# Regrouping the work of an expert layer: second-half gates applied by tile halves, selections broken up, a third sparse pair early, closing norms block by block

**Trace summary.** One profiled execution on the slowest core, in us unless ns is written; L12 is line 12 of the kernel. 1 busy time (PEld: TensorE's weight loads), 2 busy tenths in 40 slices (PEclk: granted clock), 3 DMA queues, 4 the chain that ended last, 5 costly groups with the idle time before them and its releaser, 6 DMA issues.

```text
span 3137.0 us, 29378 instructions
## 1 busy us (share of the span) xinstructions
PE 2660.9 (85%) x10878; PEld 1890.7 (60%) x10878; DVE 1662.4 (53%) x3084; ACT 830.0 (26%) x1992; POOL 933.8 (30%) x440
## 2 busy tenths in 40 slices
PE   7988898889997677887974999499897886999877
PEld 6868687578874444554652333398542445887765
DVE  1875422238877777767678766600353633455112
ACT  3123122132235531111111111221354402343121
POOL 6714376311111112222221222327001024444342
PEclk9989699999998898998987999799698898999989
DMA  3210042118876678998998999232101001222211
GB/s 130 92 53 15 1 137 85 54 46 307 277 248 227 215 256 351 407 370 356 417 364 318 374 407 415 94 113 95 44 1 41 1 31 50 96 104 97 94 67 61
DMA packets 101646, 541.81 MB, mean 173 GB/s; under 512 B 11232, under 2 KB 11872, under 8 KB 56704
## 3 DMA queue, kind: packets, MB, share of 16 engines
q1 hardware_dynamic: 64640, 271.48, 23.7%
q0 software_dynamic: 36864, 268.45, 22.2%
HBM read 529.40 MB, written 10.49 MB: 172 GB/s over the span
## 4 chain that ended last, share of the span: by engine, by line
PE 50%; DVE 21%; DMA 19%; issue 5%; ACT 5%; POOL 0%; DVEq 0%; ACTq 0%; SPq 0%; POOLq 0%
PE psum L551 10%; PE psum L552 10%; PE psum L553 10%; DMA ring<-in_expert_uv,area 10%; DMA area<-in_expert_uv,area 6%; PE psum L928 5%; DVE H L2054 3%; DMA ring<-in_expert_ut 2%; PE psum L1048 2%; PE psum L1059 2%; PE psum L1174 2%; DVE ring L2046 1%; ACT area L1457 1%; PE psum L1054 1%; DVE area L2107 1%
## 5 line engine op out<-in xcount | busy, mean ns | idle before, releaser
L928 PE MATMUL psum<-XT,ring 128*128 128x256 f32 x2048 | 467.0, 386 | 79.7 <-ACT area L1449 71.6
L584 POOL TENSOR_TENSOR ring_rounded<-ring,ring_rounded 128x2048 fp32r<-128x2048 f32 (+3 forms) x97 | 436.7, 4502 | 319.7 <-ACT ring_rounded L590 315.4
L940 PE MATMUL psum<-ring,area 128*128 128x512 f32 x1024 | 470.2, 604 | 67.5 <-DVE area L2107 40.3
L928 PEld LDWEIGHTS psum<-XT,ring 128*128 128x128 f32 x2048 | 393.9, 193 | 170.7 <-issue 108.4
L580 POOL TENSOR_TENSOR ring_rounded<-ring,vec 128x2048 fp32r<-128x2048 f32 x55 | 201.2, 3659 | 659.6 <-DMA ring<-in_stream 646.8
L940 PEld LDWEIGHTS psum<-ring,area 128*128 128x128 f32 x1024 | 189.1, 191 | 314.1 <-issue 230.4
L552 PE MATMUL psum<-area_rounded,ring_rounded 128*128 128x512 f32 (+2 forms) x968 | 373.8, 386 | 0.0
L551 PE MATMUL psum<-XT_rounded,ring_rounded 128*128 128x512 f32 (+1 forms) x904 | 357.7, 396 | 17.1 <-DVE area_rounded L603 10.3
L553 PE MATMUL psum<-XT_rounded,ring_rounded 128*128 128x512 f32 (+1 forms) x904 | 354.5, 392 | 0.0
L2409 POOL DMA_INDIRECT ring<-in_expert_uv,area x154 | 155.7, 1011 | 655.7 <-DVE H L2054 513.5
L2046 DVE CUSTOM_DVE_ANT_0 ring<-ring,area 128x1024 f32<-128x1024 f32 x154 | 188.3, 1223 | 143.4 <-DMA ring<-in_expert_uv,area 143.3
(11 more groups left out here) (390 smaller groups left out, 3788.8 us busy)
## 6 DMA issues: line engine op xcount, KB each, us to landing
ring<-in_stream SPq DMA_DIRECT2D x90, 1024.0 KB, 4.8
ring<-in_expert_ut SPq DMA_DIRECT2D x128, 512.0 KB, 7.1
ring<-in_expert_uv SPq DMA_DIRECT2D x128, 512.0 KB, 8.8
kept_gates<-area SPq DMA_DIRECT2D x32, 256.0 KB, 3.3
area<-kept_gates SPq DMA_DIRECT2D x32, 256.0 KB, 3.6
ring<-in_stream SPq DMA_DIRECT2D x4, 2048.0 KB, 7.9
ring<-in_stream SPq DMA_DIRECT2D x7, 512.0 KB, 3.4
ring<-in_expert_uv,area POOLq DMA_INDIRECT x154, 8.6
```

Of the source, the lines that this page charges most:

```text
L584: pool.tensor_tensor(low, raw, high.bitcast(F32), ALU.subtract).then_inc(S("weights_split"), 1)
L928: ins = pe.matmul(bank[:, 0:TD], DU[:, i % DS, c, :], XD[:, c, :], start=(c == 0), stop=(c == KC - 1))
L940: ins = pe.matmul(psum[2 * b + k][:], GD[:, i % HALF_I, b * P:(b + 1) * P], DV[:, i % DS, k * 512:(k + 1) * 512], start=(i == 0), stop=(i ...
```

**Old kernel.**

| | us |
|---|---|
| median of 3 runs | 3142.62 (3138.49 to 3147.8) |
| the profiled execution's own time | 3138.83 |
| its span | 3137.0 |
| mean granted TensorE clock | 0.911 |
| TensorE busy (matmul) | 2660.9 (85%) |
| VectorE busy | 1662.4 (53%) |
| ScalarE busy | 830.0 (26%) |
| GpSimd busy | 933.8 (30%) |

**Task.**

```python
s_top, i_top = lax.top_k(scores, 16)                       # per half: 128 keys
cand = s_top[..., 0, :, None] + s_top[..., 1, None, :]     # 16 x 16 sums
best, pos = lax.top_k(cand, 16)                            # 16 experts a head, 8 heads: 128 a token
gates = jax.nn.softmax(best, axis=-1)
u = expert_u[it]; v = expert_v[it]                         # rows of 1024
act = gelu(einsum("td,ted->te", xt, u))
h = h + einsum("te,ted->td", gates * act, v)
h = rms_norm(h, norm_final)                                # "final" in the kernel
...
h2 = _rmsnorm(x, g_pre_mix); proj = h2 @ w_in              # "pre", then w2_q0, w2_q1, ...
```

**Change tried.** Five things are moved. (1) The order of the pairs: two sparse pairs (heads 2 and 3, and 4 and 5, of block 0) now lie in the first phase, so that it has eleven pairs; pairs 1 to 9 carry four steps each instead of three, pairs 0 and 10 carry none (36 steps instead of 27), and the gate build carries 32 instead of 34. (2) The five later pairs no longer run as one piece: each has six places at which one tile's share of VectorE work is done, and ScalarE's exponentials for the pair come after the steps of the third of those tiles. (3) The stored gates are kept as two quarters of the tiles (256 values a partition and group for each), loaded two groups at a time and multiplied in at fixed tiles: those of tiles 64 to 95 during the first 64 rounds, those of tiles 96 to 127 during the down tiles that follow. (4) The final and the pre norm run block by block in the order 0, 2, 3, 1, and the stage barrier stands behind both instead of between them. (5) The weights w2_q0 are loaded earlier and are split by ScalarE and VectorE; GpSimd starts to split the next ones only when both norms are done.

```diff
-PAIR_STEPS = 3
-PAIRS = ([("sparse", 0, 0)] + [("dense", b, 2 * n) for b in range(2) for n in range(PH // 2)]
-         + [("sparse", 0, 2)] + [("sparse", 0, 4), ("sparse", 0, 6)] + [("sparse", 1, 2 * n) for n in range(PH // 2)])
-STEPS_START = 9 * PAIR_STEPS
-STEPS_FIRST = 34
+FIRST_FILLS = (0, 2, 4, 5)
+FILLS_AHEAD = 2
+LATER_FILLS = (0, 1, 2, 3, 4, 5)
+PAIRS = ([("sparse", 0, 0)] + [("dense", 0, 2 * n) for n in range(PH // 2)] + [("sparse", 0, 2)]
+         + [("dense", 1, 2 * n) for n in range(PH // 2)] + [("sparse", 0, 4)] + [("sparse", 0, 6)] + [("sparse", 1, 2 * n) for n in range(PH // 2)])
+STEPS_START = 9 * len(FIRST_FILLS)
+def pairs_for(q):
+    return (1, 6)[q // (2 * TOPK)] if q < 4 * TOPK else 9 + q // (2 * TOPK)
+STEPS_FIRST = 32
+QUARTER = HALF_I // 2
+def applies_at(i):
+    first = [n for n in range(GROUPS // 2) if HALF_I // 2 + 1 + 3 * n // 2 == i]
+    second = [n for n in range(GROUPS // 2, GROUPS) if HALF_I + 4 + n - GROUPS // 2 == i]
+    return first + second
+def loads_at(i):
+    applied = {n: j for j in range(NKEY) for n in applies_at(j)}
+    return [n for n in range(STORED, GROUPS) if applied[n - STORED] + 5 == i]
...
-        share = [(15 * min(k, HALF_I) + 8 * max(k - HALF_I, 0)) * free // (23 * HALF_I) for k in (i, i + 1)]
-        n = share[1] - share[0]
+        share = (16 * min(i + 1, HALF_I) + 8 * max(i + 1 - HALF_I, 0)) * free // (24 * HALF_I)
+        ready = min(2 * TOPK * (pair - 8 - (i < pair_end)), STEPS_TOTAL) if pair < 16 or i < pair_end else STEPS_TOTAL
+        n = max(min(base + share - at, ready - at, 3), 0)
...
-                if i % HALF_I == 0:
-                    pe.wait_ge(S("gates_applied"), GROUPS * (i // HALF_I + 1))
+                if i in (0, HALF_I, HALF_I + QUARTER):
+                    pe.wait_ge(S("gates_applied"), GROUPS if i == 0 else GROUPS + (i - QUARTER) * GROUPS // HALF_I)
...
-                if i in PAIR_AT:
-                    pair_steps_act(PAIR_AT[i], [])
                 for _ in range(*TILE_STEPS[i]):
                     sparse_act()
-            act_norm(act, "final", ...)
+                if i - 2 in PAIR_AT:
+                    pair_act(PAIR_AT[i - 2])
+            final_square(LAST_ORDER[0])
+            for n, b in enumerate(LAST_ORDER):
+                final_root(n, b)
+                if n + 1 < TB:
+                    final_square(LAST_ORDER[n + 1])
+                pre_square(n, b)
+                pre_root(n, b)
+            act_tile_high(act, "w2_q0")
             stage_end(act, 3)
-            act_norm(act, "pre", ...)
...
-            def kept_apply(g):
-                dve.wait_ge(S(f"kept_landed{g % STORED}"), 16 * (g // STORED + 1))
-                aw = GD[:, :, g * BANK_T:(g + 1) * BANK_T]
-                dve.tensor_tensor(aw, aw, KEPT[g % STORED].rearrange("p (t i) -> p i t", t=BANK_T), ALU.mult)\
+            def kept_apply(n):
+                half, m = divmod(n, GROUPS // 2)
+                if m == 0:
+                    dve.wait_ge(S("gelu_done"), HALF_I + QUARTER * (half + 1))
+                dve.wait_ge(S(f"kept_landed{n % STORED}"), 16 * (n // STORED + 1))
+                aw = GD[:, QUARTER * half:QUARTER * (half + 1), 16 * m:16 * (m + 1)]
+                dve.tensor_tensor(aw, aw, KEPT[n % STORED].rearrange("p (t i) -> p i t", t=16), ALU.mult)\
...
-            for i in range(NKEY):
-                if i == HALF_I:
-                    dve.wait_ge(S("gelu_done"), NKEY)
-                    for g in range(GROUPS):
-                        kept_apply(g)
-                if i in PAIR_AT:
-                    topk(PAIR_AT[i], sparse_step)
-                for _ in range(*TILE_STEPS[i]):
-                    sparse_step()
+            def dense_steps():
+                for n in applies_at(dense_at[0]):
+                    kept_apply(n)
+                for _ in range(*TILE_STEPS[dense_at[0]]):
+                    sparse_step()
+                dense_at[0] += 1
+            while dense_at[0] < NKEY:
+                i = dense_at[0]
+                if i in PAIR_AT:
+                    topk(PAIR_AT[i], dense_steps, LATER_FILLS)
+                else:
+                    dense_steps()
...
-            stage_end(dve, 3)
+            final_mean(0, LAST_ORDER[0])
+            for n, b in enumerate(LAST_ORDER):
+                final_scale(n, b)
+                if n + 1 < TB:
+                    final_mean(n + 1, LAST_ORDER[n + 1])
+                pre_scale(n, b)
+            dve.tensor_tensor(low, raw, high.bitcast(F32), ALU.subtract).then_inc(S("weights_split"), 1)
+            stage_end(dve, 3)
...
-            split_weights(pool, SPLIT_STAGES[3])
+            pool.wait_ge(S("pre_scaled"), TB)
+            pool.wait_ge(S("weights_split"), SPLIT_NO["w2_q0"] + 1)
+            split_weights(pool, SPLIT_STAGES[3][1:])
...
-                sp.dma_start(kept[g], KEPT[g % 2]).then_inc(S(f"gates_kept{g % 2}"), 16)
+                sp.dma_start(kept[:, g, :, :].rearrange("h p w -> p h w"),
+                             KEPT[g % 2].rearrange("p (h w) -> p h w", h=2)).then_inc(S(f"gates_kept{g % 2}"), 16)
```

More of the change, by code:

```diff
@@ L135 @@
 ACT_HIGHS += FFN_TILES[SLOTS:]
+ACT_HIGHS.insert(ACT_HIGHS.index("w2_kv1"), "w2_q0")
+LAST_ORDER = (0, 2, 3, 1)
 LEVELS = [1, 2, 4, 8, 16, 32]
@@ L160, in group_steps @@
     return g * STEPS_FIRST // 32, (g + 1) * STEPS_FIRST // 32
-STEPS_SECOND = 0
 STORED = 6
+QUARTER = HALF_I // 2
[6 more added lines that the diff above has]
+    return [n for n in range(STORED, GROUPS) if applied[n - STORED] + 5 == i]
 STEPS_TOTAL = NSP + 2
 def plan_tiles():
-    free = STEPS_TOTAL - STEPS_START - STEPS_FIRST - STEPS_SECOND - 6 * PAIR_STEPS
+    free = STEPS_TOTAL - STEPS_START - STEPS_FIRST
     at, pair_at, steps = STEPS_START + STEPS_FIRST, {}, []
-    pair = 10
+    base, pair, pair_end = at, 11, 0
     for i in range(NKEY):
-        if i == HALF_I:
-            at += STEPS_SECOND
-        if pair < 16 and at >= 2 * TOPK * (pair - 9) + 4:
+        if pair < 16 and i >= pair_end and at >= 2 * TOPK * (pair - 9) + 4:
             pair_at[i] = pair
-            at += PAIR_STEPS
+            pair_end = i + len(LATER_FILLS)
             pair += 1
-        share = [(15 * min(k, HALF_I) + 8 * max(k - HALF_I, 0)) * free // (23 * HALF_I) for k in (i, i + 1)]
-        n = share[1] - share[0]
+        share = (16 * min(i + 1, HALF_I) + 8 * max(i + 1 - HALF_I, 0)) * free // (24 * HALF_I)
+        ready = min(2 * TOPK * (pair - 8 - (i < pair_end)), STEPS_TOTAL) if pair < 16 or i < pair_end else STEPS_TOTAL
+        n = max(min(base + share - at, ready - at, 3), 0)
         steps.append((at, at + n))
@@ L436, in build @@
         GM = region(o, 16, T)
-        XN2 = region(o, TB, D)
         FFN_SQ = region(o + 4096, TB, D)
@@ L452, in build @@
         ON = region(o, 4, T)
+        XN2 = region(o, TB, D)
         o += 4 * T
@@ L495, in build @@
         FQ = region(14336, TB, D)
-        kept = nc.dram_tensor("kept_gates", (GROUPS, P, 512), F32).ap()
+        kept = nc.dram_tensor("kept_gates", (2, GROUPS, P, 256), F32).ap()
         block = ctx.enter_context(nc.Block())
@@ L506, in stage_end @@
             eng.wait_ge(S("stage_end"), STAGE_ENGINES * n)
-        norm_blocks = [*[(("mix", b), 1) for b in range(TB)], ("mem", 2), ("x", TB), ("peer", TB), ("final", TB), ("pre", TB), ("cq", TB),
+        norm_blocks = [*[(("mix", b), 1) for b in range(TB)], ("mem", 2), ("x", TB), ("peer", TB), *[(("last", n), 1) for n in range(2 * TB)], ("cq", TB),
                        ("ckv", TB), ("post", TB), ("ffn", TB), ("down", TB), ("ple", TB)]
@@ L513, in build, with final_no, pre_no @@
         norm_sums = {n: sum(m for _, m in norm_blocks[:j]) for j, (n, _) in enumerate(norm_blocks)}
+        LAST = norm_no[("last", 0)]
+        LAST_SUMS = norm_sums[("last", 0)]
+        def final_no(n):
+            return max(2 * n - 1, 0)
+        def pre_no(n):
+            return 2 * n + 2 if n + 1 < TB else 2 * n + 1
         def act_norm(act, name, src, dst, st, ntb=TB, ready=None):
@@ L884, in sel_transposes @@
             def sel_transposes(b):
-                pe.wait_ge(S("topk_done"), 1 + 4 * (b + 1))
+                pe.wait_ge(S("topk_done"), 5 * (b + 1))
                 for n in range(3):
@@ L1411, in sparse_act @@
                 if q % (2 * TOPK) == 0:
-                    act.wait_ge(S("topk_done"), 1 if q == 0 else 9 + q // (2 * TOPK))
+                    act.wait_ge(S("topk_done"), pairs_for(q))
                 c = q % 8
@@ L1425, in pair_steps_act @@
             def pair_steps_act(n, tiles):
[L1426 to L1433, removed]
+                for f in range(len(FIRST_FILLS)):
+                    if f == FILLS_AHEAD:
+                        pair_act(n)
+                    tiles_act(tiles[2 * f:2 * f + 2])
+                    sparse_act()
             def sel_copy(b):
@@ L1466, in gates_stage @@
                 for c in range(2):
```

(128 more changed lines are left out.)

**Predicted.** The prediction took transfers, not TensorE, to bind behind the gate build. First phase +35, gate build -4, rounds and down tiles -60 and norms -13 summed to -42 us: 3101 us, range 3070 to 3128.

**Effect.** Change in run time: -2.6%.

The changed kernel took 3062.01 us (median of 4 runs, 3055.61 to 3065.82) against 3144.73 us before (median of 4, 3138.49 to 3147.8). The ratio is 0.9737, with a 95% interval of 0.9713 to 0.9761: faster by 2.6%, 83 us. The time lies 8 us under the lower end of the forecast range, 3070 us.

The account below looks back on a forecast made before the run.

Parts of the forecast that it names:

- The bound named in the forecast: Behind the gate build transfers bind, not TensorE; they were 0.95 to 0.97 busy at 382 to 388 GB/s.
- TensorE's waits of 71.6 and 40.3 us: Behind the gate build: waits for gelus and for stored gates mostly vanish, but only transfer time left idle is won.
- The step that failed: the first phase: Before the gate build: nine more steps, some 23 us, one more selection, about 16 us; ends about 35 us later.
- Rounds and down tiles: Behind the gate build: seven steps fewer leave 304 MB at 390 to 400 GB/s; 60 us less taken.
- smaller rows of the stored gates: In rounds and down tiles: loading them gives back a few us of the 58 to 78 us gain.
- Gate build: Between first phase and rounds: it loses two steps, about 4 us less.
- Norms: Behind the last tile: gain products fall from 4.9 to about 1.3 us each with GpSimd held back; 13 us less.
- The strongest way to the other side: In the rounds: sync queue waiting for VectorE's gate products delays dense loads; rounds win only 15 us, 3158 us; slower: 0.07.
- The sum: Whole kernel: +35 - 4 - 60 - 13 = -42 us, giving 3101 us.

**Why the prediction was wrong: right way, wrong size.**

**The main cause of the gain.** The part behind the gate build (64 rounds of dense tiles on TensorE, then 64 down tiles, beside the gathered steps on VectorE) is bound by transfers, and before the change they ran dry now and then. It went from 833 to 765 us: the rate rose from 373 to 397 GB/s, worth 50 us, and seven steps' bytes (7 of 310 MB) moved to an emptier phase, worth 17 us. The largest single part of the gain that a run shows is the division of the later selections, VectorE's searches for the best experts, which before ran in one piece. With them whole again the kernel took 3094.2 us against 3139.2 us before, 36 us of the gain lost. Letting ScalarE's gelus through between the steps of a whole selection didn't bring it back: TensorE's wait for them fell from 51.1 to 21.7 us and the kernel still took 3097.0 us. In a whole selection VectorE's adds free the gather slots up to 7.6 us apart instead of every 3.8, and the transfers fell to 244 GB/s for 6 us. Not all of the 36 us is that pause: by an estimate from the rates some 13 us were lost at the end, where the gathered steps ended about 19 us before the last tile and only 105 GB/s were moved, and with ScalarE let through the sync queue's wait for VectorE's products with the stored gates rose to 98.7 us from 31.5. How much each of them has was not separated. With the stored gates applied in one block, as before, the kernel took 3078.9 us, 20 us lost. The parts overlap and don't add up exactly.

**The bound named in the forecast was right.** It said that transfers and not TensorE bind there, so that TensorE's waits of 71.6 and 40.3 us would not come back in full. With the stored gates applied in one block again, a wait of 51.0 us cost 18.9 us. The page "DMA: Bandwidth & Descriptors" of the Trainium skill, section "Specifications", gives a fabric ceiling of 435 GB/s. The trace agrees as far as it goes: no stretch looked at moved more than 419 GB/s, at a DMA share of 1.02.

**The step that failed: the first phase.** The forecast put the gate build 35 us later, for nine more steps (23 us) and one more selection (16 us). The work was sized right: VectorE's busy time in the first phase (64 up tiles beside the selections) rose from 195.5 to 231.4 us, by 36. But the phase grew by 16.5 us only, as before the change TensorE set its end and not VectorE. The forecast read one stretch, "53.73 of 60 us busy", as full. Over the whole phase VectorE was busy 195.5 of 231 us and TensorE 225.1. TensorE's last up tile ended at about 930 us, the gate build began at 931.0, and VectorE had stood still for 5.3 us just before it. The phase and the first instruction of the gate build, before the change:

```profile
700.00:931.00 231.00, 225.07 (x1030) 193.83 (x1030) 195.50 (x670) 66.57 (x177) 28.26 (x30) 1.00 0.81 283
...
L2084 DVE TENSOR_TENSOR ring<-stats,area 128x1024 f32<-128x1024 f32 x32 | 39.0, 1220 | 5.3 <-ACT area L1437 5.3
```

So of the 36 us of added work some 20 went into VectorE's idle time, which fell from 35.5 to 15.6 us. Of that, 21.6 us had been waits for ScalarE's exponentials, which are gone (first before, then after, all of VectorE's waits):

```profile
DVE XT L2032 <- ACT stats L1401: 21.6, 8, 3.4
DVE ring L2046 <- DMA ring<-in_expert_uv,area: 4.6, 1, 4.6
```
```profile
DVE H L2118 <- ACT stats L1452: 7.2, 6, 2.3
DVE ring L2110 <- DMA ring<-in_expert_uv,area: 4.0, 1, 4.0
```

What filled that wait is mostly the fourth step to a pair: with three steps the wait was 15.2 us, and with four and ScalarE's old order 4.6 us. With three steps to a pair but the added selection kept, the gate build began at 934.9 us, 3.9 us later than before the change: the added selection took the 16 us of VectorE's time that were forecast (211.3 us busy instead of 195.5) but cost 3.9 us. That the steps were cheap there and dear later is the other half: with seven of them put back behind the gate build the kernel took 3087.3 us against 3139.2 us, 29 us of the gain lost, though the gate build began 12.6 us sooner than in the changed kernel.

**Rounds and down tiles: 60 us forecast, 68 measured.** The rate was taken as 390 to 400 GB/s and came out at 397, within it; 304 MB were right too. These gave 58 to 78 us, and the forecast took a figure near the lower end, for smaller rows of the stored gates that showed no cost. The part before was taken as 838 us and measured 833.

**Gate build: 4 us forecast, 7 measured.** Two steps put back into it took the 4 us (201.5 instead of 197.4); no run shows where the other 3 us came from.

**Norms: 13 us forecast, 16 measured.** The mechanism held: the product with the norm's gain is quick once GpSimd doesn't split weights beside it. It took 4917 ns before beside GpSimd's splits and 1284 ns with GpSimd held back; with GpSimd let go again 2966 ns, and TensorE waited 32.7 us behind its last tile instead of 22.1. Before the change it waited 38.5 us, so holding GpSimd back is worth 10.6 us, and the other 5.8 us come with the rest of the new order. Missed was that the plain scaling after it gains too, from about 1.7 us (four in 6.6 us) to 0.75 us. The page "SBUF — State Buffer" of the Trainium skill, section "Who interferes with whom", states that a VectorE instruction with two SBUF inputs contends with a GpSimd instruction that reads SBUF, and that the port pair which the two share is an exclusive lock. The trace agrees for the product: its 4.9 us is about one GpSimd instruction of a split, which took 3.6 to 5.4 us each.

**The strongest way to the other side didn't happen.** The forecast feared that the sync queue, waiting for VectorE's gate products, would hold up the dense loads. It did wait for them, 31.3 us in nine pieces, the longest 8.0 us, but it had waited 29.1 us before the change as well. All of the 31.3 us lie behind 1645 us, where the DMA share was 0.93 around the middle and 0.98 after it, against 1.01 in the rounds before. With whole selections and ScalarE's gelus let through the wait rose to 98.7 us, so the fear has a ground. The 3158 us named for this case leave out the 13 us of the norms; with them the same terms give 3146 us.

**The sum.** By stretches +16.5 - 7.1 - 68.2 - 16.3 + 2.1 = -73 us against a forecast of -42; the +2.1 is what follows the norms. More than half of the difference, 18.5 of 31 us, is the first phase. The medians lie 83 us apart, as the two profiled executions sit at opposite ends of their runs.

**What to carry to other kernels.**

Where gathers wait for slots that one engine frees, look at the longest stretch in which that engine does something else: cut it up until the slots come free at the rate of the transfers, before looking at who else waits. Then look whether the streams that share the transfers still end together: one that is left over at the end may not fill them. A wait of the matrix engine in a phase bound by transfers is worth only the bytes that nothing else moved meanwhile. Before charging added work to an engine's phase, see which engine ends the phase, over all of it and not in one stretch, and subtract the idle time that the work can fill.

**What the runs showed of the hardware.**

- VectorE beside GpSimd: the product of two 128x1024 operands with a gain took 1284 ns alone and 4917 ns, or in another order 2966 ns, beside GpSimd's splits; scaling one 128x1024 operand took 754 ns alone and 2497 ns beside them. GpSimd's split was slower too: its second part took 4.5 to 4.7 us with GpSimd held back until the norms were done, and up to 5.4 us beside them.
- Five gather slots of 1 MB didn't cover a pause: with gathers issued 7.6 and 7.3 us apart instead of 3.8, the DMA share fell from 1.02 to 0.75 within 12 us.
- The smaller rows of the stored gates (1 KB instead of 2 KB; 109838 packets instead of 101646) left no loss that shows: the share of the hardware queue went from 23.7% of 3137 us to 24.2% of 3064 us, that is 743 and 741 us.
